# A mixture-of-experts layer: x over two queues, biases turned earlier, first room freed by rows, loads reordered, last units by columns

**Profiler page.** How to read it: one execution, slowest core, us unless ns; L and a number is a source line. 1 busy time by engine, 2 the same in 40 slices (tenths; PEclk the granted TensorE clock), 3 DMA queues, 4 the chain that set the end, 5 groups by cost and what they waited for, 6 DMA issues and landing times.

```text
span 1018.7 us, 12239 instructions
## 1 busy us (share of the span) xinstructions
PE 972.9 (96%) x4610; PEld 415.3 (41%) x4610; DVE 207.2 (20%) x503; ACT 124.7 (12%) x269; POOL 100.1 (10%) x184
## 2 busy tenths in 40 slices
PE   9999999999999898998989899999999999898997
PEld 5755534343434343443434343343434343332432
DVE  1484321121212121101212111101212121101212
ACT  1052010101111111100110111101111101100111
POOL 0100101010101010010101001010101010010000
PEclk9999999999999899999999999999999999999999
DMA  8995999999999999999999999999999999999996
GB/s 316 277 429 193 388 427 420 429 426 430 427 428 431 427 428 430 426 431 428 427 431 425 421 421 428 430 427 427 429 427 428 430 428 428 428 430 428 428 424 270
DMA packets 36085, 417.83 MB, mean 410 GB/s; under 512 B 4588, under 2 KB 6268, under 8 KB 11364
## 3 DMA queue, kind: packets, MB, share of 16 engines
q1 hardware_dynamic: 35728, 417.25, 97.8%
q10 hardware_dynamic: 340, 0.34, 0.1%
HBM read 416.52 MB, written 1.06 MB: 410 GB/s over the span
## 4 chain that ended last, share of the span: by engine, by line
PE 61%; DMA 35%; SPq 1%; DVE 1%; issue 1%; POOL 0%; ACT 0%; DVEq 0%
PE bank L1207 22%; DMA gu<-in_w_gate_up_dram 18%; DMA dn<-in_w_down_dram 17%; PE bank L1260 16%; PE bank L1173 5%; PE bank L1236 4%; PE bank L1045 3%; PE bank L1247 3%; PE bank L964 1%; PE bank L1276 1%; PE bank L965 1%; PE bank L988 1%; SPq L251 1%; DMA w_in_sb<-in_w_in_dram 1%; PE bank L1294 0%
## 5 line engine op out<-in xcount | busy, mean ns | idle before, releaser
L1207 PE MATMUL bank<-gu,xe 128*64 128x512 f32 x2032 | 445.9, 593 | 17.1 <-DMA gu<-in_w_gate_up_dram 17.1
L1207 PEld LDWEIGHTS bank<-gu,xe 128*64 128x64 f32 x2032 | 151.0, 137 | 304.9 <-issue 273.1
L1260 PE MATMUL bank<-dn,ae 128*64 128x512 f32 x992 | 229.0, 613 | 21.3 <-DMA dn<-in_w_down_dram 21.0
L857 DVE TENSOR_TENSOR guf<-bank,b_gu 128x512 f32<-128x512 f32 x64 | 44.0, 687 | 697.3 <-PE bank L1247 697.3
L1260 PEld LDWEIGHTS bank<-dn,ae 128*64 128x64 f32 x992 | 71.1, 140 | 157.5 <-issue 140.2
L463 ACT ACTIVATE gu_sb<-bank 128x512 f32<-128x512 f32 x64 | 38.2, 597 | 417.8 <-PE bank L1207 401.1
L419 POOL COPY pick_now<-picks 128x4 f32 (+2 forms) x47 | 8.8, 187 | 775.2 <-PE bank L1294 762.6
L1236 PE MATMUL bank<-y_sb,scatter 64*128 64x512 f32 x248 | 70.0, 641 | 0.0
L1173 PEld LDWEIGHTS bank<-hot,x_sb 128*128 128x128 f32 x480 | 57.7, 196 | 11.4 <-issue 11.4
L1173 PE MATMUL bank<-hot,x_sb 128*128 128x128 f32 x480 | 60.5, 285 | 0.0
L1247 PEld LDWEIGHTS bank<-const,gu_sb 128*128 128x128 f32 x256 | 35.7, 209 | 48.8 <-ACT gu_sb L463 25.9
(11 more groups left out here) (161 smaller groups left out, 342.1 us busy)
## 6 DMA issues: line engine op xcount, KB each, us to landing
gu<-in_w_gate_up_dram SPq DMA_DIRECT2D x127, 2048.0 KB, 26.9
dn<-in_w_down_dram SPq DMA_DIRECT2D x61, 2048.0 KB, 20.6
w_in_sb<-in_w_in_dram SPq DMA_DIRECT2D x8, 384.0 KB, 7.6
gu<-in_w_down_dram SPq DMA_DIRECT2D x3, 1024.0 KB, 30.8
w_in_sb<-in_w_in_dram SPq DMA_DIRECT2D x8, 256.0 KB, 7.8
w_out_sb<-in_w_out_dram SPq DMA_DIRECT2D x1, 2048.0 KB, 13.2
w_out_sb<-in_w_out_dram SPq DMA_DIRECT2D x2, 1024.0 KB, 13.3
dn<-in_w_down_dram SPq DMA_DIRECT2D x2, 1024.0 KB, 7.5
```

What stands on the lines that cost most here:

```text
L857: nc.vector.tensor_tensor(guf[:, :].rearrange("p (j c s) -> p j c s", j=2, c=4), T, bias, ALU.add).then_inc(turned_read, 1)
L1207: ins = mm(bank[n // 2][SLOTS * (n % 2):SLOTS * (n % 2 + 1), :].rearrange("q (m c) -> q m c", c=4), xe[:, 2 * k + r, p, :], by_part[:, r, ...
L1260: ins = mm(bank[3][SLOTS * n:SLOTS * (n + 1), :], ae[:, u, r % 2, r // 2, :], dn[u][:, r * D + n * HALF:r * D + (n + 1) * HALF], start=u = ...
```

**Starting point.**

- time, median of 3: 1021.81 us (1020.49 to 1022.02)
- profiled execution: 1020.74 us, span 1018.7 us
- TensorE busy: 972.9 us (96%), granted clock 0.991 on average
- VectorE, ScalarE, GpSimd busy: 207.2, 124.7, 100.1 us
- moved by DMA: 417.83 MB, mean 410 GB/s
- TensorE waits for down weights, for gate-up weights: 21.0 us (12 waits), 17.1 us (20 waits)
- TensorE busy from 7.3 to 31.0 us: 23.67 of 23.70 us
- copy of the last expert's result on ScalarE: 0.60 us from 1011.51

**Computes.**

```python
h = rmsnorm(x, norm1); z = h @ w_in                    # x is 256 x 1024, float32
y_fourier = fourier_mixer(z[..., :512], w_fourier)
y_attn = windowed_gqa(q, k, v, sinks, rel_bias)        # q, k, v: the other columns of z
x = x + concat(rmsnorm(y_fourier), rmsnorm(y_attn)) @ w_out
h2 = rmsnorm(x, norm2)
logits = h2 @ w_router + b_router                      # 32 experts, top 4 of a token
gates = softmax(top4(logits))
# for every (token, expert) chosen:
gu = h2 @ w_gate_up[e] + b_gate_up[e]                  # 1024 x 2048 for each expert
g, up = min(gu[:, ::2], 7), clip(gu[:, 1::2], -7, 7)
y = (g * sigmoid(1.702 * g) * (up + 1)) @ w_down[e] + b_down[e]   # 1024 x 1024
out = x + sum(gates * y)
```

**Change tried.**

- The first half of x comes in two pieces on two queues: tokens 0 to 127 from SyncE, tokens 128 to 255 from ScalarE's queue. The warm-up matmuls at the start are shortened.
- The transposes of the gate and up biases go from the first expert, where they used bank 3, to the place before it (bank 1); two of the four passes that put x into the running sums move behind, one of these behind the loop's first part.
- The first gate-up room is given back in two halves, by rows: its first half is loaded again when TensorE has used it.
- For experts 16 to 19 (the loop trip `MIXED` and the one behind it) the order of gate-up and down loads shifts by one unit with each expert; before, it shifted within two experts.
- Of the last expert, gate-up units 2 and 3 are loaded and multiplied by column halves (both units' first halves, then both second halves), and the last down piece by column halves instead of rows. Scatter and gate transposes of this expert are placed anew.

```diff
     ident_in = sem("ident_in")
     const_in, norm_in, rows_in, misc_in, bgu_in, wf_in, bdown_in = (sem(n) for n in ("const_in", "norm_in", "rows_in", "misc_in", "bgu_in", "wf_in", "bdown_in"))
     x_in = [sem(f"x_in{h}") for h in range(2)]
+    x_in_t1 = sem("x_in_t1")
     win_in = [sem(f"win_in{k}") for k in range(KD)]
     winf_in = sem("winf_in")
     woutf_in, wouta_in, bias_out, toep_in, late_in = (sem(n) for n in ("woutf_in", "wouta_in", "bias_out", "toep_in", "late_in"))
@@ -237,8 +238,10 @@
     turned, turned_read, gate_ready, sig_ready, act_ready = (sem(n) for n in ("turned", "turned_read", "gate_ready", "sig_ready", "act_ready"))
     gates_by_token = sem("gates_by_token")
     hot_ready, scat_ps, scat_sb, pool_step, moe_step, scattered, pool_turn = (sem(n) for n in ("hot_ready", "scat_ps", "scat_sb", "pool_step", "moe_step", "scattered", "pool_turn"))
-    last_gu_in, last_dn_in = sem("last_gu_in"), sem("last_rows_of_dn_in")
+    last_gu_in = [sem(f"last_gu_in{n}") for n in range(4)]
+    last_half_in = sem("last_half_in")
     dn_half_used, dn_half_in = sem("dn_half_used"), sem("dn_half_in")
+    gu_row_used, gu_row_in = sem("gu_row_used"), sem("gu_row_in")
     last_y = [sem(f"last_y{h}") for h in range(2)]
     last_y_sb = [sem(f"last_y_sb{h}") for h in range(2)]
     last_scat = [sem(f"last_scat{h}") for h in range(2)]
@@ -268,17 +271,14 @@
 
     @block.sync
     def _(sp):
-        def load_x(h):
-            for t in range(NT):
-                sp.dma_start(x_sb[:, t, h * HALF:(h + 1) * HALF], x[0, t * P:(t + 1) * P, h * HALF:(h + 1) * HALF]).then_inc(x_in[h], 16)
-
-        load_x(0)
+        sp.dma_start(x_sb[:, 0, 0:HALF], x[0, 0:P, 0:HALF]).then_inc(x_in[0], 16)
         w_in_v = w_in[0].rearrange("(k p) n -> p k n", p=P)
         for k in range(KD):
             sp.dma_start(w_in_sb[:, k, FW:INW], w_in_v[:, k, FW:INW]).then_inc(win_in[k], 16)
             if k == 2:
-                sp.wait_ge(x_in[0], 16 * NT)
-                load_x(1)
+                sp.wait_ge(x_in[0], 16)
+                for t in range(NT):
+                    sp.dma_start(x_sb[:, t, HALF:D], x[0, t * P:(t + 1) * P, HALF:D]).then_inc(x_in[1], 16)
             if k == 3:
                 sp.dma_start(const[:, P:NCONST], consts[:, P:NCONST]).then_inc(const_in, 16)
                 sp.dma_start(rel_sb[0:NB, :], rel_bias).then_inc(misc_in, 16)
@@ -332,6 +332,13 @@
                 sp.wait_ge(dn_used, 2 * DN_UNITS * g + (DN_UNITS * p + u + 1))
                 load_dn(sp, (2 * g + (p + 1)) % E, u)
 
+        def first_gu():
+
+            sp.wait_ge(gu_row_used, 1)
+            sp.dma_start(gu[0][:, 0:2 * D], w_gu_v[2, 0][:, 0:2 * D]).then_inc(gu_row_in, 16)
+            sp.wait_ge(gu_used, 1)
+            sp.dma_start(gu[0][:, 2 * D:4 * D], w_gu_v[2, 0][:, 2 * D:4 * D]).then_inc(gu_in[0], 16)
+
         def first_dn():
 
             sp.wait_ge(dn_half_used, 1)
@@ -344,7 +351,8 @@
 
         sp.wait_ge(s["trips_ready"], 1)
         last_pair = load_count(sp, 0)
-        next_gu(0, 0)
+        first_gu()
+        next_gu(0, 0, range(1, GU_UNITS))
         first_dn()
         next_gu(0, 1)
         next_dn(0, 1)
@@ -354,31 +362,35 @@
                 next_dn(g, p)
         sp.wait_ge(s["bgu_ps"], 1)
         sp.dma_start(b_down_sb[0:E, :], b_down[0]).then_inc(bdown_in, 16)
-        for p in range(2):
-            next_gu(MIXED, p, range(2 - p))
-            next_dn(MIXED, p)
-            next_gu(MIXED, p, range(2 - p, GU_UNITS))
+        for n in range(4):
+            g, p = MIXED + n // 2, n % 2
+            next_gu(g, p, range(3 - n))
+            next_dn(g, p)
+            next_gu(g, p, range(3 - n, GU_UNITS))
         last_but_one = load_count(sp, 1)
-        with sp.Fori(MIXED + 1, last_but_one) as g:
+        with sp.Fori(MIXED + 2, last_but_one) as g:
             for p in range(2):
                 next_dn(g, p)
                 next_gu(g, p)
         next_dn(last_but_one, 0)
         next_gu(last_but_one, 0)
         next_dn(last_but_one, 1)
-        next_gu(last_but_one, 1, range(GU_UNITS - 1))
-
-        sp.wait_ge(gu_used, 2 * GU_UNITS * last_but_one + 2 * GU_UNITS)
-        for a, done in enumerate((last_gu_in, gu_in[GU_RING - 1])):
-            sp.dma_start(gu[GU_RING - 1][:, :].rearrange("p (r n) -> p r n", r=2)[:, :, a * D:(a + 1) * D],
-                         w_gu_v[E - 1, GU_UNITS - 1].rearrange("p (r n) -> p r n", r=2)[:, :, a * D:(a + 1) * D]).then_inc(done, 16)
+        next_gu(last_but_one, 1, range(GU_UNITS // 2))
+
+        for a in range(2):
+            for k in range(GU_UNITS // 2, GU_UNITS):
+                sp.wait_ge(gu_used, 2 * GU_UNITS * last_but_one + (GU_UNITS + k + 1))
+                sp.dma_start(gu[GU_UNITS + k][:, :].rearrange("p (r n) -> p r n", r=2)[:, :, a * D:(a + 1) * D],
+                             w_gu_v[E - 1, k].rearrange("p (r n) -> p r n", r=2)[:, :, a * D:(a + 1) * D]).then_inc(last_gu_in[2 * a + k - GU_UNITS // 2], 16)
         for q in range(LAST_DN):
             sp.wait_ge(gu_used, 2 * GU_UNITS * last_pair + (q + 1))
             if q < LAST_DN - 1:
                 sp.dma_start(gu[q][:, 0:2 * D], w_dn_v[E - 1, q // 2][:, q % 2 * 2 * D:(q % 2 + 1) * 2 * D]).then_inc(gu_in[q], 16)
                 continue
-            sp.dma_start(gu[q][:, 0:D], w_dn_v[E - 1, 1][:, 2 * D:3 * D]).then_inc(gu_in[q], 16)
-            sp.dma_start(gu[q][:, D:2 * D], w_dn_v[E - 1, 1][:, 3 * D:4 * D]).then_inc(last_dn_in, 16)
+
+            for n, done in enumerate((gu_in[q], last_half_in)):
+                sp.dma_start(gu[q][:, 0:2 * D].rearrange("p (r n) -> p r n", r=2)[:, :, n * HALF:(n + 1) * HALF],
+                             w_dn_v[E - 1, 1][:, 2 * D:4 * D].rearrange("p (r n) -> p r n", r=2)[:, :, n * HALF:(n + 1) * HALF]).then_inc(done, 16)
 
         for t in range(NT):
             sp.wait_ge(final_sb[0], t + 1)
@@ -464,6 +476,7 @@
 
         a.dma_start(ident, consts[:, 0:P]).then_inc(ident_in, 16)
         a.dma_start(rows_sb[0:KD, :], norm1.rearrange("l (a p) -> (l a) p", p=P)).then_inc(norm_in, 16)
+        a.dma_start(x_sb[:, 1, 0:HALF], x[0, P:SEQ, 0:HALF]).then_inc(x_in_t1, 16)
         a.dma_start(rows_sb[COL_F:COL_A, :], g_fourier_out.rearrange("l (a p) -> (l a) p", p=P)).then_inc(rows_in, 16)
         a.dma_start(rows_sb[COL_A:COL_Q, :].rearrange("c (i d) -> c i d", i=HKV), g_attn_out[0].rearrange("(i c d) -> c i d", i=HKV, d=HD)).then_inc(rows_in, 16)
         for at, v in ((COL_Q, q_norm), (COL_K, k_norm)):
@@ -471,8 +484,9 @@
             a.dma_start(rows_sb[at:at + 1, :].rearrange("p (i d) -> p i d", d=HD), v.unsqueeze(1).broadcast_to([1, P // HD, HD])).then_inc(rows_in, 16)
         a.dma_start(rows2_sb[0:KD // 2, :], norm2.rearrange("l (q n) -> (l q) n", n=2 * P)).then_inc(rows_in, 16)
 
-        for h in range(2):
-            a.wait_ge(x_in[h], 16 * NT)
+        a.wait_ge(x_in[0], 16)
+        a.wait_ge(x_in_t1, 16)
+        a.wait_ge(x_in[1], 16 * NT)
         for t in range(NT):
             nc.scalar.activation(scrap[:, :], x_sb[:, t, :], ACT.Square, accum_out=ss1[:, t:t + 1]).then_inc(s["sq_done"], 1)
             a.wait_ge(s["sq_done"], t + 1)
@@ -546,11 +560,16 @@
         second_norm(1, (0,), ss2_half[:, 0:1])
         transposed(1, 0)
         second_norm(1, (1,), ss2_half[:, 1:2])
-        exps_of_logits(1)
         a.wait_ge(s["bgu_ps"], 1)
         for j in range(2):
             copy(b_gu[:, j, :].rearrange("p (c m) -> p m c", m=4),
-                 bank[3][:, 2 * P * j:2 * P * (j + 1)].rearrange("p (m c) -> p m c", m=4)).then_inc(s["bgu_sb"], 1)
+                 bank[1][:, 2 * P * j:2 * P * (j + 1)].rearrange("p (m c) -> p m c", m=4)).then_inc(s["bgu_sb"], 1)
+
+        exps_of_logits(1)
+
+        def sigmoid(i, half):
+            a.wait_ge(gate_ready, 2 * i + (half + 1))
+            nc.scalar.activation(half_sig[:, half, :], gate_c[:, half, :], ACT.Tanh, scale=ALPHA / 2).then_inc(sig_ready, 1)
 
         def iteration(g, p, last=False):
 
@@ -561,11 +580,13 @@
             if begun:
                 a.wait_ge(turned, 2 * i)
             copy(gu_sb[:, 0, :], bank[0][:, :]).then_inc(gu_copied, 1)
+            if last:
+                sigmoid(i, 0)
             a.wait_ge(gu_used, 2 * GU_UNITS * g + GU_UNITS * (p + 1))
             copy(gu_sb[:, 1, :], bank[1][:, :]).then_inc(gu_copied, 1)
-            for half in range(2):
-                a.wait_ge(gate_ready, 2 * i + (half + 1))
-                nc.scalar.activation(half_sig[:, half, :], gate_c[:, half, :], ACT.Tanh, scale=ALPHA / 2).then_inc(sig_ready, 1)
+            if not last:
+                sigmoid(i, 0)
+            sigmoid(i, 1)
             a.wait_ge(scat_ps, i + 1)
             if begun:
                 a.wait_ge(scattered, i)
@@ -906,8 +927,8 @@
         def unread(n):
             mm(bank[7][:, 0:n], picks[:, 0:P // 4, :].rearrange("p a n -> p (a n)"), picks[:, 0:n // 4, :].rearrange("p a n -> p (a n)"), start=True, stop=True)
 
-        for n in range(2):
```

(89 more changed lines are left out.)

**Effect.** Run time went up by 0.52%.

| | before | changed |
|---|---|---|
| median | 1021.02 us (7 runs, 1020.27 to 1022.02) | 1025.41 us (7 runs, 1024.58 to 1028.78) |
| profiled execution | 1020.74 us, span 1018.7 us | 1027.21 us, span 1025.2 us |
| TensorE busy | 972.9 us | 976.0 us |
| DMA, mean over the span | 410 GB/s | 408 GB/s |

The changed kernel is slower by 4.4 us in the median: ratio 1.0052, 95% interval 1.004 to 1.0064. Its runs also lie further apart, 4.2 us against 1.8 us. The profiled execution is one of its longer ones, 1.8 us above the median.

A forecast was written before the change was run, and what follows sets the result against it. The prediction took the kernel as bound by its DMA engines at 428 GB/s over most of the span. Its terms 0.3 + 1.2 + 2.0 = 3.5 us, taken as 3.2, gave 1018.6 us, range 1016.8 to 1020.9.

The forecast's parts named there:

- The start: Input matmuls: one piece of x fewer issued ahead of the first input weights gives 0.3 us.
- The bias transposes: Ahead of the first expert they fill the place of one pass of running sums; first down unit moves up 1.0 us.
- The first room by rows: First expert, 110 to 115 us: first half of the room reloaded 1.7 us earlier; 1.2 us of gain counted.
- The load order over four experts: Reordered loads fall in the long stretch bound by the DMA engines; worth 0.
- The end: Last expert: column units start work earlier, 1.4 us; with the first output half's copy hidden, 2.0 us together.
- The way to a loss that the prediction named: Finer last loads move slower and reordered loads idle the DMA engines once, costing 4 us, near 1022.5 us; slower: 0.04.

**Why the prediction was wrong.**

The forecast was a gain of 3.2 us, from 1021.8 (the median of three runs known then) to 1018.6 us; the kernel lost 4.4 us in the median, a ratio of 1.0052. **The main cause is the second piece of x on ScalarE's queue: with that edit alone in the old kernel, shortened warm-up included, the time went from 1020.67 to 1024.79 us, a ratio of 1.0043 (1.0031 to 1.0056).** Taken back from the changed kernel, the same edit brought the ratio from 1.0052 down to 1.0025 (1.0015 to 1.0036). A second, smaller cause is a fall of TensorE's clock that the new place of the bias transposes brings in part of the executions. The gains that were forecast for the first expert and for the end did not come.

**The start, forecast 0.3 us of gain.** This is the step that failed most. The prediction looked at the chain, saw the first input weights issued behind two pieces of x, and took one piece away from in front of them. They were indeed issued earlier, at 1.19 and not at 1.65 us, but TensorE no longer waited for them: the prediction did not ask when the moved piece would land, and put that at nothing. On ScalarE's queue it is third, behind two small loads, issued at 1.80 us; SyncE had issued its own piece of x and was issuing three pieces of the input weights (from 1.19 us on). The piece of x landed 6.15 us after its issue, where the four pieces before took 4.0 us in the median. TensorE, which had transposed x at 5.3 us, stood still for 3.16 us until 8.08:

```profile
1.19 1.36 SPq L277 DMA_DIRECT2D w_in_sb<-in_w_in_dram  x3
1.80 0.36 ACTq L479 DMA_DIRECT2D x_sb<-in_x_dram  x1
8.08 0.63 PE L948 MATMUL bank<-const,x_sb 128*128 128x128 f32 x4 [3.16 <-DMA x_sb<-in_x_dram]
```

The Trainium skill, in "DMA: Bandwidth & Descriptors", section "Issuing engines are not separate DMA queues", says that loads issued from different engines run on the same 16 DMA engines and that a second issuing engine saves only time to issue. This trace agrees: from 4 to 8 us the DMA share was 1.00, and the piece of x, which shared those engines with the input weights, took 6.15 us and landed at 7.95 us, where both pieces had landed by 5.25 us when SyncE issued them ahead of the weights. Of these 2.7 us about 0.6 is the later issue; how the rest divides between the loads ahead of it on its queue and the weights was not separated.

Behind the standstill the granted clock fell, and was 0.50 (1.2 GHz) from about 8.7 to 12 us: the first two passes of 512 columns took 2.04 us in the chain, against 1.12 us before. In the changed kernel with two more warm-up matmuls, which keep TensorE busy meanwhile, the same instructions took 1.10 us, and the router's last matmuls came at 102.60 us and not at 104.12. In the kernel before they came at 100.88 us. So the 3.24 us split into 1.7 us for the late landing and 1.5 us for the clock. Nothing later gives them back: up to the first expert the chain runs through TensorE, and behind that the stream of weights begins as much later, with the same 417 MB to move. With the longer warm-up the median time did not move measurably (1025.26 us, runs from 1021.89 to 1027.66); the split rests on the traces.

**The bias transposes, forecast to fill the place of one pass of running sums at no cost.** At full clock this was right: from the router's last matmuls to the first expert it took 6.93 us in both of the profiles with this order that stayed at full clock, against 6.86 us before. But eight transposes of 64 columns now follow sixteen matmul passes of 32 columns, and the clock can fall right behind. Of five profiled executions with this order three show it, and the stretch then took 8.44, 9.37 and 9.68 us, that is 1.6 to 2.8 us more. Of four without this order none shows it. Alone, the new place cost a ratio of 1.0011 (1.0001 to 1.0021) and spread the runs over 4.6 us. With one pass of 512 columns between the router and the transposes the ratio was 0.9994 (0.9985 to 1.0003) and the spread 2.5 us. That moves the same instructions only, so the order makes the difference and not the amount of work, as far as two intervals that just touch can tell. That it does so by the clock rests on one profile of either kernel, and a second fall of the clock near 676 us, described below, lengthens some executions too and was not held apart. In the changed kernel the three longest of seven executions (1027.21 to 1028.78 us) have a mean granted clock of 0.985 to 0.987 and the four others (1024.58 to 1025.41 us) one of 0.990 to 0.992, which fits; but in the kernel before the mean varies as much without such a difference in time. The median of the changed kernel is one of the four, so it is x and not this fall that sets it. The Trainium skill, in "TensorE: Matmul & The Clock Gate", section "Part 4: PE-mode transpose", says that a transpose does not count as busy for the clock in the way a matmul does. The traces agree with this as far as they go: TensorE had no gap there and still lost its clock. They do not separate the transposes from the narrow router matmuls, and near 676 us the clock falls within plain matmuls.

**The first room by rows, forecast 1.2 us of gain.** The half reload did start earlier, 2.3 us behind the first expert's start where the first reload stood at 3.7 us, but there was no gain. The prediction named the first down unit as the next stop of the stream; in fact every reload in between is also released by TensorE, one unit after another, with 2.1 us of other work before the third. In the kernel with rows, load order and last units alone the DMA engines moved 306 GB/s from 110 to 115 us (239 before), and then 375 and 396 GB/s up to 136 us, where they had moved 429 and 425. In the sum they moved 9.7 MB instead of 10.1 MB. In all four profiles with the halves the rate from 7.3 to 12.3 us behind the expert's start is 336 to 367 GB/s, in the five without them 419 to 442. That the early start was spent on a stream with little queued behind it is likely but not shown, and why the rate is below the full one while the DMA share reads 0.94 to 0.98 was not isolated. The transposes left the first expert as forecast, and the first down load was issued 22.1 us behind the expert's start and not 23.1; what that is worth could not be told from the runs: in the old kernel with the transposes moved behind one wide pass the ratio was 0.9994 (0.9985 to 1.0003). Both together brought nothing either: in the changed kernel with the longer warm-up, whose first expert ran at full clock, the DMA engines moved 408 GB/s over the 60 us from that expert's start, 408 in the kernel before, and 410 in the two old kernels with the transposes moved and the room given back whole.

**The load order over four experts, forecast 0.** Nothing contradicts this: from 300 to 940 us both kernels move 428 GB/s. It was not run alone.

**The end, forecast 2.0 us of gain.** It gained nothing and lost some 0.5 us. From the start of the last expert's second unit to the end of its down matmuls it took 21.8 us before, 22.3 us in the changed kernel, and 22.3 us in the kernel with rows, order and end alone. TensorE's work before and changed (start us, us, engine, line, op, out<-in, count, wait before it):

```profile
989.68 3.65 PE L1207 MATMUL bank<-gu,xe 128*64 128x512 f32 x16 [1.15 <-DMA gu<-in_w_gate_up_dram]
993.27 1.13 PE L1236 MATMUL bank<-y_sb,scatter 64*128 64x512 f32 x4
994.59 3.65 PE L1207 MATMUL bank<-gu,xe 128*64 128x512 f32 x16 [0.19 <-DMA gu<-in_w_gate_up_dram]
1004.39 7.09 PE L1276 MATMUL bank<-gu,ae 128*64 128x512 f32 x32
```

```profile
995.72 3.65 PE L1234 MATMUL bank<-gu,xe 128*64 128x512 f32 x16 [1.15 <-DMA gu<-in_w_gate_up_dram]
999.30 1.13 PE L1268 MATMUL bank<-y_sb,scatter 64*128 64x512 f32 x4
1000.36 1.94 PE L1251 MATMUL bank<-gu,xe 128*64 128x512 f32 x8
1010.19 0.75 PE L1280 MATMUL bank<-const,gu_sb 128*128 128x128 f32 x4 [0.33 <-ACT gu_sb L475]
1010.86 7.14 PE L1309 MATMUL bank<-gu,ae 128*64 128x512 f32 x32
```

The prediction read the landing at 994.5 us as the point from which TensorE works without a gap. But TensorE had waited only 0.19 us for it: the gapless stretch really begins at 989.68 us, with the second unit. Smaller pieces cannot start work sooner on an engine that has none free. The last landing did not matter either: the prediction put it at 1009.2 us, counting 6 MiB behind 994.5, but only 5.3 MB were still to come and the DMA engines fell still by 1009 us, with TensorE busy until 1011.5. Busy time by window in the kernel before (TensorE first; clock, DMA share and GB/s last):

```profile
1005.00:1010.00 5.00, 5.00 (x26) 1.60 (x24) 1.43 (x5) 0.69 (x2) 0.00 (x0) 1.00 0.46 185
```

The end was bound by TensorE and its work was not made less. On the contrary, a scatter that used to cover the copy before the last transposes was moved ahead, and a wait of 0.33 us appeared. The overlap of the first output half's copy did not come either: ScalarE began its copy at 1017.98 us and VectorE the other half's at 1018.04. Why the first half was not released sooner is open.

The way to a loss that the prediction named, slower last loads and DMA engines that stand still once in the reordered stretch, was not the one that came. The last transfers did end up to 1 us later, counted from the second unit's start, but TensorE did not wait for them.

The parts add up in the rough: 1.0043 for x, 1.0011 for the biases and 1.0008 for the rest make 1.0062, against 1.0052 (1.004 to 1.0064) measured for all together. The share of x is less certain than that sum looks: 0.43% where x is changed alone, 0.27% where it alone is put back.

**What to carry to other kernels.**

When a load is moved to another queue, price the moved load as well as the one that gets ahead: its place in the new queue and what the shared DMA engines already have before it. To find out whether a stage is bound by landings or by the engine, go back through its waits until one is long; a wait of 0.2 us marks no start. And try a wide matmul between two groups of narrow matmuls or transposes: the same instructions in that order were 1.3 us shorter here, and the long executions did not come.

**What the runs showed of the hardware.**

TensorE's granted clock can fall to 0.50 (1.2 GHz) while TensorE is busy without a gap. Besides the stretch behind the router, three of the nine profiled executions (the two with only x, or x and the rows, put back, and the one with the biases alone) show it near 676 us for some 7 us. It begins within the last of eight passes with weights of 32 rows, which add the down biases. They take 4.0 to 4.2 us there, and 3.7 us in the kernel before. Passes and busy time by window in the kernel with only x put back:

```profile
673.78 4.17 PE L1155 MATMUL bank<-b_down_sb,gates_t 32*128 32x512 f32 x8
675.00:680.00 5.00, 5.00 (x10) 1.36 (x10) 0.00 (x0) 0.00 (x0) 0.00 (x0) 0.69 0.99 423
680.00:685.00 5.00, 5.00 (x16) 1.55 (x18) 0.00 (x0) 0.00 (x0) 0.00 (x0) 0.63 1.01 429
700.00:705.00 5.00, 5.00 (x26) 1.70 (x24) 0.89 (x2) 0.39 (x2) 1.57 (x2) 1.00 0.93 360
```

Twenty microseconds later the DMA rate drops to 360 GB/s, and over 660 to 750 us the three profiles with this fall show 421 to 424 GB/s where the six others show 428. Worked out from these rates, that is an estimated 0.8 to 1.5 us. So a low clock can cost time even in the stretch that is bound by the DMA engines. The eight passes stand in the kernel before as well, whose one profile shows a clock of 1.00 there; how often it falls in each kernel was not measured.

The clock falls elsewhere too, in every profile, several times between 345 and 590 us. In the kernel before it does so behind a wait of 3.15 us for down weights that ends at 346.12 us:

```profile
345.00:350.00 5.00, 3.88 (x10) 1.24 (x12) 0.00 (x0) 0.00 (x0) 0.17 (x1) 0.52 1.02 436
```

The down passes behind the wait take 10.0 us there and not 7.1, but the DMA rate stays full (436 GB/s), so this fall costs nothing that the profile shows.
